# Both diagonals of the matmul array in an RWKV-7 scan: half of the heads on the other diagonal, units that write pairs of PSUM banks, sample states two at a time

## The chip, the cores and the metric

The kernel runs on one core of a Trainium2 chip, as one program. The metric is the device time of one execution in microseconds (us), taken from three runs. The core has a matmul engine (TensorE, PE in the profile, with its weight loads as PEld), three engines for elementwise work (VectorE or DVE, ScalarE or ACT, GpSimd or POOL) and a sync engine (SyncE or SP) that issues most DMAs. Matmuls read their operands from the on-chip memory SBUF and write into PSUM, which here is eight banks of 128 partitions x 512 float32. TensorE is an array of 128 rows x 128 columns. A matmul of 64 rows x 64 columns uses one quarter of it, and the four quarters are called tiles here. Two tiles that share neither rows nor columns form a diagonal.

## The reference, cut to what matters

One inference step of a four-layer trunk, for a prompt of 256 tokens and for 8 samples of 4 new tokens each. Layers 0 and 3 mix tokens with RWKV-7; 16 heads of width 64 each carry a 64 x 64 state S, which is stepped token by token:

```python
def _rwkv7_scan(r, w, k, v, kk, a, S0):
    def step(S, inp):
        r_t, w_t, k_t, v_t, kk_t, a_t = inp
        sa = jnp.einsum('bhvk,bhk->bhv', S, kk_t)
        S = (S * w_t[:, :, None, :] - sa[..., None] * (kk_t * a_t)[:, :, None, :]
             + v_t[..., None] * k_t[:, :, None, :])
        return S, jnp.einsum('bhvk,bhk->bhv', S, r_t)
```

Afterwards the output o is normalised per head, a bonus term sum(r*k*r_k)*v is added, the result is gated, and it is multiplied by the 1024 x 1024 matrix rwkv_w_o. The prompt starts from a zero state, the samples from states that come from memory, and all final states are outputs.

## The kernel before, in words

The other layers, the projections and the FFNs are large float32 matmuls and take most of the time; the change does not touch them. What it touches is the scan of layers 0 and 3, written for the prompt in chunks of 64 tokens (four chunks, n = 0 to 3). The 16 heads are stored two by two: index c (0 to 7) and half hh (partitions 0 to 63 or 64 to 127). For each chunk and head a 64 x 64 triangular matrix is inverted, then the chunks are chained through the state.

The order is written out by hand. `invert64(j, r, ...)` (L684) inverts chunks 2r and 2r+1 together. It first makes two Gram products a chunk (L695), then does five doubling levels in `levels64`. A level is a product E per chunk (L722: 16 matmuls), which VectorE masks, and a pair of products T per chunk (L734 and L737: 32 matmuls; 16 in the last level), which VectorE adds onto the inverse and its transpose. Between these steps `unit(between)` takes one unit of other work of the scan from a generator: `first_fill` beside chunks 0 and 1, `second_fill` beside chunks 2 and 3. After both, `last_fill` runs alone. The units come from

- `prepare(j, n)`: products of a chunk and transposes of V, K, B (L858, L872, L886);
- `chain(j, n)`: right-hand side (L906, L918), solve (L942), the state read (L930), the state update (L956, L959), the output (L974, L978);
- `sample_begin` and `sample_pair(j, m)`, m = 0 to 3: the samples' states for two values of c, brought in by POOL's DMA queue, transposed (L1077), read (L1093 to L1144), updated (L1156, L1160), transposed back (L1171) and sent out by DMAs that ACT issues (L2124);
- `bonus` (L795), `post(j, n)` (L811, L820: matmuls of 128 rows x 128 columns with 512 columns streamed) and `last_state` (L834).

ACT and DVE walk the same units in the same order and copy or combine what PE left in PSUM. Each wait stands in the instruction stream of its engine, so an engine that waits holds up everything behind it. `woven` and the yields "pair" and "last" let a unit of this kind mix its matmuls with those of a T step.

All these matmuls use one 64 x 64 (or smaller) tile. In a unit, head hh reads the rows of half hh and writes the columns of the other half (`TOK[hh]`), or, in E, T and the solve, of the same half. So the matmuls of one unit use one diagonal of the array, and alternate between its two tiles. A float32 matmul leaves two matmul records and two weight loads in the trace. Outside the scan, `rwo` (the product with rwkv_w_o, first record L537) follows; its weights are split into w_hi by ACT (L1744) and w_lo by DVE (L2519), in slabs of 128 x 2048, the first of them inside `last_fill`.

PSUM is eight banks, bk[0] to bk[7]: E and T use 2 and 3, the chain 4 and 5, the other units take 0, 1, 6 and 7 in rotation (`spare()`). An output of one unit fills one bank (512 columns) and is drained by one instruction.

## Time and profile before

| | |
|---|---|
| runs | 2283.25, 2259.02, 2259.79 us; median 2259.79 |
| profiled execution: span | 2273.9 us, mean granted TensorE clock 0.936 |
| its own time | 2283.25 us: the only run long enough for that span; 9.35 us lie outside it |
| PE busy / DVE / ACT / POOL | 91% / 65% / 43% / 24% of the span |
| scan of layer 0 | 163.9 to 349.3 us (first matmul of rwo), 185.4 us |
| scan of layer 3 | 1811.7 to 1994.7 us, 183.0 us |

The two scans are 16% of the span. Each falls into three stages, which the texts below call stage 1 (`invert64(j, 0)` with `first_fill`), stage 2 (`invert64(j, 1)` with `second_fill`) and stage 3 (`last_fill`, to the first matmul of rwo). In layer 0 they end at 227.8, 305.3 and 349.3 us, in layer 3 at 1871.3, 1947.9 and 1994.7 us. A row of a timeline gives the start, the time from the first start to the last end of so many like instructions, and in square brackets what ended an idle time of the engine before it. "issue" there means that the engine waited for nothing that the profile shows.

### The profile page before, as it was taken

The page shows a single profiled execution, that of the slowest core. Times are in us where ns is not written, and L with a number is a line of the kernel's source. Part 1 is how long each engine was busy: PE and PEld are TensorE (multiplying, and loading weights), DVE is VectorE, ACT ScalarE, POOL GpSimd, SP SyncE. Part 2 cuts the span into 40 slices and gives each one's busy share as a digit, 9 for nine tenths or more (in the row PEclk, how much of TensorE's full clock was granted, in tenths as well). Part 3 has the DMA queues.
Part 4 walks back from the last instruction along what each step waited for, and adds up shares of the span by engine and source line. Part 5 has one row for each costly group of instructions (what it writes and reads, how often), then busy time and mean ns, then how long its engine had stood idle before and what let it go on. Part 6 is the DMA issues. An engine that isn't in the chain of part 4 may idle for free.

```text
span 2273.9 us, 54683 instructions
## 1 busy us (share of the span) xinstructions
PE 2061.1 (91%) x23459; PEld 1896.9 (83%) x23459; DVE 1483.2 (65%) x2211; ACT 977.8 (43%) x1660; POOL 546.5 (24%) x934
## 2 busy tenths in 40 slices
PE   4999987999999787899989798899979899879998
PEld 3898876999878775899979777899958888679997
DVE  3685464897367556499645674899367755548963
ACT  2551134554456503455535433555346411345553
POOL 7000000453024111046201450266000200004530
PEclk9899998999989978899999887999979899989999
DMA  3430113454424413255535253354424201224552
GB/s 91 145 124 22 32 34 110 149 167 161 132 88 136 120 56 91 81 163 166 166 120 159 90 168 102 111 167 161 137 90 155 77 22 32 62 82 156 163 165 85
DMA packets 272112, 257.77 MB, mean 113 GB/s; under 512 B 30708, under 2 KB 267222, under 8 KB 271870
## 3 DMA queue, kind: packets, MB, share of 16 engines
q1 hardware_dynamic: 221472, 219.49, 30.1%
q10 hardware_dynamic: 45870, 20.44, 3.4%
q0 software_dynamic: 4528, 14.33, 2.3%
q8 instruction: 186, 3.05, 0.6%
q14 instruction: 56, 0.46, 0.1%
HBM read 235.69 MB, written 18.54 MB: 112 GB/s over the span
## 4 chain that ended last, share of the span: by engine, by line
PE 54%; DVE 6%; ACT 3%; issue 2%; ACTq 1%; POOL 0%; DVEq 0%; POOLq 0%
PE wide L537 7%; PE wide L539 7%; PE wide L538 7%; PE bank L537 7%; PE bank L539 6%; PE bank L538 6%; DVE arena L2519 3%; PE wide L548 2%; PE wide L737 1%; PE wide L722 1%; PE wide L734 1%; ACT arena L1744 1%; DVE arena L2516 1%; PE bank L488 1%; PE wide L488 1%
## 5 line engine op out<-in xcount | busy, mean ns | idle before, releaser
L2519 DVE TENSOR_TENSOR w_lo<-ring,w_hi 128x2048 fp32r<-128x2048 f32 (+1 forms) x208 | 477.6, 2297 | 323.7 <-ACT w_hi L1744 309.0
L537 PE MATMUL wide<-arena_rounded,w_hi 128*128 128x288 f32 x1632 | 498.2, 305 | 50.5 <-DVE arena_rounded L2519 34.2
L538 PE MATMUL wide<-arena_rounded,w_hi 128*128 128x288 f32 x1632 | 490.8, 301 | 0.0
L537 PE MATMUL bank<-arena_rounded,w_hi 128*128 128x288 f32 x1632 | 490.0, 300 | 0.0
L539 PE MATMUL wide<-arena_rounded,w_lo 128*128 128x288 f32 x1632 | 489.7, 300 | 0.0
L538 PE MATMUL bank<-arena_rounded,w_hi 128*128 128x288 f32 x1632 | 485.0, 297 | 0.0
L539 PE MATMUL bank<-arena_rounded,w_lo 128*128 128x288 f32 x1632 | 483.8, 296 | 0.0
L1744 ACT ACTIVATE w_hi<-ring 128x2048 fp32r<-128x2048 f32 (+1 forms) x208 | 391.6, 1884 | 141.4 <-PE bank L539 71.4
L537 PEld LDWEIGHTS wide<-arena_rounded,w_hi 128*128 128x128 f32 x1632 | 315.8, 194 | 63.7 <-issue 40.4
L2516 DVE SCALAR_TENSOR_TENSOR arena<-arena,pv 128x304 f32<-128x304 f32 (+2 forms) x512 | 302.1, 599 | 24.9 <-ACT arena L1744 9.4
L538 PEld LDWEIGHTS wide<-arena_rounded,w_hi 128*128 128x128 f32 x1632 | 316.3, 194 | 0.4
L539 PEld LDWEIGHTS wide<-arena_rounded,w_lo 128*128 128x128 f32 x1632 | 316.4, 194 | 0.0
L538 PEld LDWEIGHTS bank<-arena_rounded,w_hi 128*128 128x128 f32 x1632 | 310.3, 190 | 0.6
L537 PEld LDWEIGHTS bank<-arena_rounded,w_hi 128*128 128x128 f32 x1632 | 310.0, 190 | 0.9
L539 PEld LDWEIGHTS bank<-arena_rounded,w_lo 128*128 128x128 f32 x1632 | 310.7, 190 | 0.0
L1744 ACT ACTIVATE arena<-wide 128x32 f32<-128x32 f32 (+4 forms) x347 | 109.6, 346 | 376.4 <-PE wide L539 198.0
L1744 ACT ACTIVATE arena<-bank 128x32 f32<-128x32 f32 (+4 forms) x292 | 84.1, 323 | 277.9 <-PE bank L539 142.2
L3593 POOL COPY arena<-arena 128x16 f32<-128x16 f32 (+1 forms) x200 | 156.9, 785 | 182.8 <-DVE arena L2516 169.3
L2519 DVE TENSOR_TENSOR arena<-arena 128x256 f32<-128x256 f32 (+6 forms) x326 | 176.1, 565 | 33.8 <-ACT arena L1744 28.8
L1744 ACT ACTIVATE arena<-arena 128x288 f32<-128x288 f32 (+4 forms) x329 | 171.3, 549 | 57.8 <-DVE arena L2516 36.1
L2516 DVE SCALAR_TENSOR_TENSOR arena<-arena,pv,rstd 128x288 f32<-128x288 f32 x128 | 63.4, 511 | 109.5 <-ACT rstd L1744 109.5
L3602 POOL COPY arena<-arena 128x2 f32<-128x2 f32 (+1 forms) x200 | 90.1, 450 | 168.9 <-ACT arena L1744 162.6
(486 smaller groups left out, 2717.2 us busy)
## 6 DMA issues: line engine op xcount, KB each, us to landing
ring<-in_ffn_w_up SPq DMA_DIRECT2D x88, 1024.0 KB, 5.1
ring<-in_ffn_w_down SPq DMA_DIRECT2D x32, 896.0 KB, 4.7
ring<-in_rwkv_w_rkv SPq DMA_DIRECT2D x24, 1024.0 KB, 5.1
ring<-in_ffn_w_down SPq DMA_DIRECT2D x16, 1024.0 KB, 5.1
ring<-in_gdn_w_in SPq DMA_DIRECT2D x16, 1024.0 KB, 5.7
ring<-in_hgrn_w_in SPq DMA_DIRECT2D x16, 1024.0 KB, 5.5
ring<-in_rwkv_w_o SPq DMA_DIRECT2D x8, 1024.0 KB, 5.2
sraw<-in_state_rwkv_wkv POOLq DMA_DIRECT2D x32, 128.0 KB, 3.0
```

The lines of the kernel that those rows point to most:

```text
L488: mm = nc.tensor.matmul(bk[b][0:m, 0:T], w(k, q), rhs(k), start=(k == 0), stop=(k == nk - 1))
L537: nc.tensor.matmul(out, wh, xh, start=first, stop=False)
L538: nc.tensor.matmul(out, wh, xl, start=False, stop=False)
L539: return nc.tensor.matmul(out, wl, xh, start=False, stop=last)
L548: mm = nc.tensor.matmul(bk[b][:, 0:T], ones[:, :], src[:, c, :], start=(c == 0), stop=(c == KC - 1))
L722: mm = nc.tensor.matmul(bk[b][rows, c * 64:c * 64 + 64], LT[g][rows, c, :], TF[g][rows, c, :], start=True, stop=True)
L734: nc.tensor.matmul(bk[b][rows, c * 32:c * 32 + 32].rearrange("p (b t) -> p b t", t=h), tt_[g][rows, c, :], halves(EL[g][rows, c, :], h, 0) ...
L1744: return nc.scalar.activation(out, in_, f, bias=bias, scale=scale)
L2516: return V.scalar_tensor_tensor(out=out, in0=a, scalar=s, in1=b, op0=o0, op1=o1)
L2519: return V.tensor_tensor(out, a, b, op)
L3593: G.tensor_copy(s[:, :, 0:lead], hv[:, :, :, c]).then_inc(signal("hist_in"), 1)
L3602: G.tensor_copy(lv[:, 0, :, c], ext[:, NPR:NPR + lead])
```

## The change: what it does

The heads with c of 4 and more are put on the other diagonal. `token_rows(c)`, `solver_rows(c, hh)` and `place(c, hh)` say where a head's rows are now, and the order `HEADS` makes any four consecutive matmuls of a unit use all four tiles. A unit's outputs go to two banks, bk[b] for one diagonal's part and bk[b+1] for the other; three such pairs rotate (`two_banks`), `one_bank` takes half of a pair for small units, and the chain has the pair 6, 7. The two names bank0 and bank1 are gone, since wide0 to wide3 are the eight banks.

Units become larger and fewer. `prepare` has four units instead of six, `chain` three instead of up to six (solve, state read, update and output are one unit), `sample_pair` seven instead of eleven: both values of c are transposed, read, updated and sent together, with operations on 128 x 1024 in place of two on 128 x 512. ACT then issues four output DMAs one after the other instead of two and two. The number of units offered beside the levels drops from 34 to 26 in `first_fill` and from 50 to 34 in `second_fill`; each `invert64` has places for 32.

`invert64` makes a third Gram product, so that VectorE can mask the start of the inverse straight from PSUM: 16 more matmuls a chunk, 64 more a scan (2479 before, 2543 now). By stage the program's matmuls are 941, 1140 and 398 before, and 973, 1172 and 398 now. All other products keep their number and shape. The diff, cut to its core:

```diff
-        bank = [ctx.enter_context(nc.psum_tensor(f"bank{i}", [P, 512], F32)) for i in range(2)]
-        wide = [ctx.enter_context(nc.psum_tensor(f"wide{i}", [P, 1024], F32)) for i in range(3)]
-
-        bk = [bank[0][:, :], bank[1][:, :]] + [wide[i // 2][:, (i % 2) * 512:(i % 2 + 1) * 512] for i in range(6)]
+        wide = [ctx.enter_context(nc.psum_tensor(f"wide{i}", [P, 1024], F32)) for i in range(4)]
+
+        bk = [wide[i // 2][:, (i % 2) * 512:(i % 2 + 1) * 512] for i in range(8)]
...
+        HEADS = [(i + 4 * e, hh) for i in range(4) for e in range(2) for hh in range(2)]
+
+        def token_rows(c):
+
+            return HALF[c // 4]
+
+        def solver_rows(c, hh):
+
+            return HALF[hh ^ (c // 4)]
+
+        def place(c, hh):
+
+            return 4 * hh + c % 4
+
+        def sample_rows(p, hh):
+
+            return HALF[hh ^ p]
...
+            def two_banks():
+
+                b = state["next"] % 3 * 2
+                state["next"] += 1
+                if state["half"] == b + 1:
+                    state["half"] = None
+                return b
+
+            def one_bank():
+
+                if state["half"] is None:
+                    b = two_banks()
+                    state["half"] = b + 1
+                    return b
+                b = state["half"]
+                state["half"] = None
+                return b
+
+            def wait_both(b):
+
+                for e in range(2):
+                    pe.wait_ge(*freed(b + e))
...
             def invert64(j, r, between):
 
                 B_ = S[1]
                 for g in range(2):
                     n = 2 * r + g
-                    for q in range(2):
-                        b = spare() if q else 2 + g
-                        pe.wait_ge(*freed(b))
-                        for c in range(KC):
-                            for hh, rows in enumerate(HALF):
-                                w, x = B_[rows, c, chunk(n)], AR[rows, 0, c, chunk(n)]
-                                mm = nc.tensor.matmul(bk[b][TOK[hh], c * 64:c * 64 + 64], w if q == 0 else x,
-                                                      x if q == 0 else w, start=True, stop=True)
+                    b = two_banks()
+                    wait_both(b)
+                    for c, hh in HEADS:
+                        rows, at = HALF[hh], c % 4 * 64
+                        w, x = B_[rows, c, chunk(n)], AR[rows, 0, c, chunk(n)]
+                        nc.tensor.matmul(bk[b + hh][token_rows(c), at:at + 64], w, x, start=True, stop=True)
+                        mm = nc.tensor.matmul(bk[b + hh][token_rows(c), 256 + at:320 + at], x, w, start=True, stop=True)
+                    mm.then_inc(filled["vector"], 1)
+                    result("vector", b, b + 1)
+                    b = two_banks()
+                    wait_both(b)
+                    for c, hh in HEADS:
+                        rows, at = HALF[hh], c % 4 * 64
+                        mm = nc.tensor.matmul(bk[b + hh][solver_rows(c, hh), at:at + 64], B_[rows, c, chunk(n)],
+                                              AR[rows, 0, c, chunk(n)], start=True, stop=True)
+                    mm.then_inc(filled["vector"], 1)
+                    result("vector", b, b + 1)
+                    unit(between)
+                levels(j, r, between)
...
+                    for g in range(2):
+                        if l == 1:
+                            pe.wait_ge(sem("inverse_begun"), after(pe, "inverse_begun"))
+                        else:
+                            pe.wait_ge(drained["vector"], kt[g] + 1)
+                        b = two_banks()
+                        wait_both(b)
+                        for c, hh in HEADS:
+                            rows, k, at = token_rows(c), place(c, hh), c % 4 * 64
+                            mm = nc.tensor.matmul(bk[b + hh][solver_rows(c, hh), at:at + 64], LT[g][rows, k, :], TF[g][rows, k, :],
+                                                  start=True, stop=True)
                         mm.then_inc(filled["vector"], 1)
-                        result("vector", b)
-                    unit(between)
-                levels64([TT[2 * r], TT[2 * r + 1]], [("inverse", j, 2 * r), ("inverse", j, 2 * r + 1)], between, True)
-
-            def unit(between):
-
-                while next(between, "end") in ("pair", "last"):
+                        ke[g] = result("vector", b, b + 1)
+                        unit(between)
+                    for g in range(2):
+                        pe.wait_ge(drained["vector"], ke[g] + 1)
+                        b = two_banks()
+                        wait_both(b)
+                        T_ = TT[2 * r + g]
+                        for i in range(4):
+                            quad = [(i + 4 * e, hh) for hh in range(2) for e in range(2)]
+                            if l < CH_LEVELS - 1:
+                                for c, hh in quad:
+                                    rows, k, at = solver_rows(c, hh), place(c, hh), c % 4 * 32
+                                    nc.tensor.matmul(bk[b + hh][token_rows(c), at:at + 32].rearrange("p (b t) -> p b t", t=h),
+                                                     T_[rows, k, :], halves(EL[g][rows, k, :], h, 0), start=True, stop=True)
+                            for c, hh in quad:
+                                rows, k = solver_rows(c, hh), place(c, hh)
+                                mm = nc.tensor.matmul(bk[b][rows, 128 + k * 32:160 + k * 32].rearrange("p (b t) -> p b t", t=h),
+                                                      EL[g][rows, k, :], halves(T_[rows, k, :], h, 1), start=True, stop=True)
+                            if i == 1:
+                                unit(between)
+                        mm.then_inc(filled["vector"], 1)
+                        kt[g] = mark["inverse", j, 2 * r + g] = result("vector", b, b + 1)
+                        unit(between)
...
+                k_us = result("scalar", 6, 7)
                 if n:
-                    pe.wait_ge(*freed(5))
-
-                    def read_state(c):
+                    o = two_banks()
+                    wait_both(o)
+                    for c in (0, 4, 1, 5, 2, 6, 3, 7):
                         for rows in HALF:
-                            last_mm["mm"] = nc.tensor.matmul(bk[5][rows, c * 64:c * 64 + 64], s0[rows, c, :], AR[rows, 1, c, chunk(n)],
-                                                             start=(c == 0), stop=False)
-
-                    yield from woven(read_state, KC)
-                    last_mm["mm"].then_inc(signal("state_read"), 1)
+                            mm = nc.tensor.matmul(bk[o + c // 4][rows, c % 4 * 64:c % 4 * 64 + 64], s0[rows, c, :],
+                                                  AR[rows, 1, c, chunk(n)], start=(c % 4 == 0), stop=False)
+                    mm.then_inc(signal("state_read"), 1)
...
+                hear_state_out()
+                move_both(sout[:, :].rearrange("p (e f) -> p e f", e=2), 512)
                     for hh in range(2):
                         act.dma_start(OUT["sample_wkv"][j, :, 2 * (2 * m + p) + hh].rearrange("b v k -> v b k"),
-                                      sou[p][TOK[hh]].rearrange("v (b k) -> v b k", b=NB)).then_inc(sem("sample_state_out"), 16)
-                    state["out"] += 32
-                    yield
+                                      sou[p][sample_rows(p, hh)].rearrange("v (b k) -> v b k", b=NB)).then_inc(sem("sample_state_out"), 16)
+                state["out"] += 64
+                yield
```

The prediction speaks of three places. The first is TensorE in the second `invert64` of layer 0, two T steps with chain(0) in between (L734 and L737 before are L786 and L790 now; L956, L959, L974, L978 are L1007, L1010, L1023, L1027). Before:

```order
L734 MATMUL wide<-ysb,arena 64x32 [waits drained_by_vector]
L734 MATMUL wide<-ysb,arena 64x32
L737 MATMUL wide<-arena,ysb 64x32 x2
L734 MATMUL wide<-ysb,arena 64x32 x2
L737 MATMUL wide<-arena,ysb 64x32 x2
L734 MATMUL wide<-ysb,arena 64x32 x2
L737 MATMUL wide<-arena,ysb 64x32 x2
L734 MATMUL wide<-ysb,arena 64x32 x2
L737 MATMUL wide<-arena,ysb 64x32 x2
L956 MATMUL wide<-ring 64x64 [waits drained_by_vector,drained_by_scalar]
```

Now:

```order
L786 MATMUL wide<-ysb,arena 64x32 [waits drained_by_vector]
L786 MATMUL wide<-ysb,arena 64x32 x3
L790 MATMUL wide<-arena,ysb 64x32 x4
L786 MATMUL wide<-ysb,arena 64x32 x4
L790 MATMUL wide<-arena,ysb 64x32 x4
L1007 MATMUL wide<-ring 64x64 [waits drained_by_vector,drained_by_scalar]
```

The number of matmuls is the same (16 in the half of a T step that is seen here); what was alternated in twos on one diagonal is alternated in fours over all four tiles.

The second place is ACT at the end of `last_fill` (`sout` holds the samples' states on their way out, `tm` there takes the solved values of chunk 3, `w_hi` is the first slab of rwo). Before:

```order
L1744 ACTIVATE sout<-wide 128x512 [waits filled_for_scalar,sample_state_out,norm_rstd]
L2124 DMA out_sample_wkv<-sout 64x8x64 [waits drained_by_scalar]
L2124 DMA out_sample_wkv<-sout 64x8x64
L1744 ACTIVATE sout<-bank 128x512 [waits filled_for_scalar]
L2124 DMA out_sample_wkv<-sout 64x8x64 [waits drained_by_scalar]
L2124 DMA out_sample_wkv<-sout 64x8x64
L1744 ACTIVATE w_hi<-ring 128x2048 [waits filled_for_scalar,weights_landed0]
L1744 ACTIVATE tm<-wide 128x512 [waits filled_for_scalar]
```

Now:

```order
L1752 ACTIVATE sout<-wide 128x1024 [waits filled_for_scalar,sample_state_out,norm_rstd]
L2139 DMA out_sample_wkv<-sout 64x8x64 [waits drained_by_scalar]
L2139 DMA out_sample_wkv<-sout 64x8x64 x3
L1752 ACTIVATE tm<-wide 128x512 [waits filled_for_scalar]
L1752 ACTIVATE arena<-wide 128x8x64 [waits filled_for_scalar,drained_by_scalar]
L1752 ACTIVATE w_hi<-ring 128x2048 [waits filled_for_scalar,weights_landed0,drained_by_scalar]
```

The copy of the solved values and the copy of chunk 3's output (arena, 128x8x64) now stand ahead of w_hi.

The third place is DVE at the same end (the rows of `arena` and `arena_rounded` at 128x8x64 are `post(2)`, those at 128x8x32 the samples' part, `tm` the new state). Before:

```order
L2519 TENSOR_TENSOR arena<-arena 128x8x64 [waits norm_rstd,sample_state_new]
L2519 TENSOR_TENSOR arena<-arena,pv 128x8x64 [waits norm_free]
L2519 TENSOR_TENSOR arena<-arena 128x8x64 [waits vector_chain] x2
L2856 CAST arena_rounded<-arena 128x8x64 [waits vector_chain]
L2519 TENSOR_TENSOR arena_rounded<-arena,arena_rounded 128x8x64 [waits vector_chain]
L2519 TENSOR_TENSOR w_lo<-ring,w_hi 128x2048 [waits hi_ready]
L2516 SCALAR_TENSOR_TENSOR arena<-bank,arena 128x8x32 [waits filled_for_vector]
L2519 TENSOR_TENSOR tm<-tm,wide 128x512 [waits filled_for_vector,drained_by_vector]
L2519 TENSOR_TENSOR tm<-tm,cen 128x512 [waits drained_by_vector]
L2519 TENSOR_TENSOR arena<-arena 128x8x32 [waits norm_rstd,state_ready]
```

Now:

```order
L2534 TENSOR_TENSOR tm<-tm,wide 128x512 [waits filled_for_vector,sample_state_new]
L2534 TENSOR_TENSOR tm<-tm,cen 128x512 [waits drained_by_vector]
L2534 TENSOR_TENSOR w_lo<-ring,w_hi 128x2048 [waits hi_ready,state_ready]
L2534 TENSOR_TENSOR arena<-arena 128x8x64 [waits norm_rstd]
L2534 TENSOR_TENSOR arena<-arena,pv 128x8x64 [waits norm_free]
L2534 TENSOR_TENSOR arena<-arena 128x8x64 [waits vector_chain] x2
L2903 CAST arena_rounded<-arena 128x8x64 [waits vector_chain]
L2534 TENSOR_TENSOR arena_rounded<-arena,arena_rounded 128x8x64 [waits vector_chain]
L2531 SCALAR_TENSOR_TENSOR arena<-wide,arena 128x8x32 [waits filled_for_vector]
L2534 TENSOR_TENSOR arena<-arena 128x8x32 [waits norm_rstd,drained_by_vector]
```

The state update has moved ahead of w_lo, and the five operations of post(2) behind it; the subtraction for the samples' part (128x8x32) now stands directly ahead of the operation that waits for its norm.

## Rows read from the trace of the kernel before

**Rows 1.** The page: engines, clock by slices, instruction queue (packets, MB, share).

```profile
PE 2061.1 (91%) x23459; PEld 1896.9 (83%) x23459; DVE 1483.2 (65%) x2211; ACT 977.8 (43%) x1660; POOL 546.5 (24%) x934
...
PEclk9899998999989978899999887999979899989999
...
q8 instruction: 186, 3.05, 0.6%
```

**Rows 2.** Windows: us; PE, PEld, DVE, ACT, POOL busy (instructions); clock; DMA share; GB/s.

```profile
163.90:227.80 63.90, 60.99 (x1880) 52.49 (x1880) 37.39 (x71) 7.02 (x14) 2.73 (x4) 0.92 0.08 20
227.80:305.30 77.50, 73.81 (x2278) 65.34 (x2280) 41.00 (x75) 16.03 (x31) 5.45 (x8) 1.00 0.13 31
305.30:349.30 44.00, 31.71 (x809) 25.43 (x804) 25.45 (x42) 17.56 (x28) 0.96 (x1) 0.92 0.27 77
1811.70:1871.30 59.60, 56.74 (x1883) 49.56 (x1885) 37.30 (x70) 7.03 (x14) 2.75 (x4) 1.00 0.09 22
1871.30:1947.90 76.60, 73.14 (x2278) 64.74 (x2275) 40.94 (x75) 15.96 (x31) 5.43 (x8) 1.00 0.13 31
1947.90:1994.70 46.80, 33.27 (x812) 26.39 (x807) 25.54 (x42) 17.62 (x28) 0.96 (x1) 0.89 0.26 72
206.00:216.00 10.00, 10.00 (x153) 7.65 (x154) 3.40 (x9) 0.22 (x1) 0.00 (x0) 0.50 0.01 3
```

**Rows 3.** Timeline of PE: units on four tiles, on one diagonal, and a gap.

```profile
171.00 1.10 PE L1029 MATMUL bank<-ident,arena 64*32 64x64 f32 x64
...
1813.69 1.02 PE L999 MATMUL wide<-arena 64*32 64x32 f32 x96
1814.64 2.08 PE L695 MATMUL wide<-arena 64*64 64x64 f32 x64
1816.65 0.53 PE L1013 MATMUL bank<-arena 64*32 64x64 f32 x21
1817.63 0.41 PE L1013 MATMUL bank<-arena 64*32 64x64 f32 x11 [0.45 <-issue]
```

**Rows 4.** Timeline of PE where two units on different diagonals meet, layer 0.

```profile
247.97 0.22 PE L858 MATMUL bank<-arena 64*64 64x64 f32 x1
247.98 0.22 PE L722 MATMUL wide<-arena 64*64 64x64 f32 x1
247.98 0.22 PE L858 MATMUL bank<-arena 64*64 64x64 f32 x1
```

**Rows 5.** Timeline of PE: four idle times inside steps of the levels, layer 3.

```profile
1843.87 0.30 PE L737 MATMUL wide<-arena,ysb 64*64 64x32 f32 x4 [0.43 <-issue]
...
1847.34 0.24 PE L734 MATMUL wide<-ysb,arena 64*64 64x32 f32 x1 [0.21 <-issue]
...
1851.28 0.27 PE L722 MATMUL wide<-arena 64*64 64x64 f32 x2 [0.22 <-issue]
...
1855.30 0.19 PE L737 MATMUL wide<-arena,ysb 64*64 64x32 f32 x1 [0.15 <-issue]
```

**Rows 6.** Timeline of ACT at the end of last_fill, layer 3.

```profile
1969.61 1.29 ACTq L2124 DMA_DIRECT2D out_sample_wkv<-sout  x2
...
1972.96 1.91 ACT L1744 ACTIVATE w_hi<-ring 128x2048 fp32r<-128x2048 f32 x1 [1.42 <-issue]
1974.78 0.58 ACT L1744 ACTIVATE tm<-wide 128x512 f32<-128x512 f32 x1
```

**Rows 7.** Timeline of DVE at the end of last_fill, layer 3.

```profile
1974.91 2.29 DVE L2519 TENSOR_TENSOR w_lo<-ring,w_hi 128x2048 fp32r<-128x2048 f32 x1 [1.72 <-ACT w_hi L1744]
...
1979.93 0.69 DVE L2519 TENSOR_TENSOR tm<-tm,cen 128x512 f32<-128x512 f32 x1
...
1990.59 0.69 DVE L2519 TENSOR_TENSOR arena<-arena 128x512 f32<-128x512 f32 x1 [5.35 <-ACT arena L1744]
```

**Rows 8.** Timeline of PE at the end of last_fill, layer 3.

```profile
1975.41 0.48 PE L956 MATMUL wide<-ring 64*64 64x64 f32 x4 [3.65 <-ACT tm L1744]
...
1994.70 0.61 PE L537 MATMUL wide<-arena_rounded,w_hi 128*128 128x288 f32 x1 [7.27 <-DVE arena_rounded L2519]
```

541 lines of the change are left out of this document (258 added, 283 removed).

## The prediction, as it was put on record

> **What bounds the kernel now.** I read the page first, for the clock and the share of each engine, and then windows over the two scans, since the change touches nothing else: 185.4 us in layer 0 and 183.0 us in layer 3. PE is busy in 95% of stages 1 and 2 and in about 71% of stage 3; DVE has 37 and 41 us of work in stages 1 and 2 [rows 2]. So PE sets the pace. The question is which part of PE.
>
> The first answer is the array. On one diagonal 64 records of the Gram products take 2.08 us; without the last record's own time of about 0.2 us that is 29 ns a record. Units that already use four tiles pack closer: 64 records in 1.10 us (14 ns each), 96 smaller ones in 1.02 us (9 ns) [rows 3]. Where an E step and a `prepare` unit on the other diagonal meet, records start in pairs within 0.01 us, then again 0.05 us later [rows 4]. So four tiles do run at once, and by the array alone the dense stages could lose half of their time.
>
> The second answer speaks against that. PE stops inside steps where nothing is to be waited for: "issue" ends idle times at 1843.87, 1847.34, 1851.28 and 1855.30 us, in the middle of E or T steps [rows 5]. They are 3.47, 3.94 and 4.02 us apart, 3.81 in the mean. The page shows a queue named instruction with 186 packets of 16.4 KB (3.05 MB), against 46918 matmul and load records [rows 1]: 252 a packet, thus 126 matmul records. 126 records at 29 ns are 3.65 us, just under the distance of the gaps. I read this so: PE's instructions come in blocks of 126 records, and a new block can follow the last no faster than about every 3.5 to 4 us. One block tells the array from the supply. Before the gap at 1817.63 us there are 21 records of L1013, 64 of L695 and 41 of L999 [rows 3]: 0.6 + 1.9 + 0.4 = 2.9 us of array work, from about 1814.15 us on. The next record still came only 3.5 us after that start.
>
> So one diagonal's pace and the supply's pace nearly coincide. Taking away the first leaves the second.
>
> **The change, by stage.** The program's matmuls times two records, divided by 126, give blocks: before 14.9, 18.1 and 6.3 for the three stages, after 15.4, 18.6 and 6.3 (the third Gram product adds half a block to each `invert64`). The unknown is the time per block with four tiles. Bounds: 3.81 us (mean of the gaps, nothing gained) and 3.2 us (an estimate: the smallest distance, 3.47, less the 0.2 to 0.3 us by which a faster start of the block may call for the next sooner; no row shows it). I take 3.65, the mean of 3.5 (the block with little array work, which is nearest to the new kind) and 3.81.
>
> Stage 1. Layer 3 now spends 59.6 us [rows 2], 2.8 us over 14.9 blocks of 3.81 us; that rest is waits on DVE, whose number of operations stays. After: 15.4 x 3.65 + 2.8 = 59.0, a gain of 0.6. Layer 0 takes 63.9 us [rows 2], among other things because the clock is at its lower level, 1.2 GHz (0.50), from 206 to 216 us [rows 2], right after units whose matmuls stream 8 columns (L1105). At that level a four-tile step lasts about what one diagonal lasts at 2.4 GHz, which the supply allows for, so I take 59.0 there too: 4.9 gained.
>
> Stage 2. 76.6 us [rows 2] are 7.6 over 18.1 x 3.81. Part of that are 512-column matmuls and array time over the supply's, and part are waits on ACT and DVE, which stay; I keep 4. After: 18.6 x 3.65 + 4 = 71.9, a gain of 4.7 in layer 3 and 5.6 in layer 0 (from 77.5).
>
> The larger operations on DVE and ACT (128 x 1024 for two of 128 x 512, one mask from PSUM instead of one from SBUF) hold the same elements; I cost them at nothing, hidden behind PE, with 37 and 41 us of DVE in stages of 59 and 72. If that cover went, DVE would be the next bound (second rival). The longer wait for four DMA issues on ACT (1.29 us per two [rows 6]) holds back the unit's successors by one issue pair; in stages 1 and 2 PE has levels to go on with. The three rotating pairs instead of four single banks, and the two PSUM waits per unit, I also cost at nothing for that reason; the worst of it is in the third rival.
>
> Stage 3. There is no level beside it, and order counts. Now ACT issues two and two DMAs, does w_hi (1.91 us) and only then copies the solved values, at 1974.78 us [rows 6]; PE waits 3.65 us for it [rows 8]. In the new order w_hi comes after, so the state update can end some 2 to 3.5 us sooner than at 1980.6 us [rows 7] (1.9 for w_hi, the rest from four tiles). But DVE then has more to do in line. Now 14.1 us pass from there to the first matmul of rwo at 1994.70 [rows 7, 8]. After: w_lo 2.3 [rows 7]; the five operations of post(2), 4.1 like those of post(3) from 1990.59 us on [rows 7, 8]; the samples' part, whose norm's round through ACT and PE is no longer covered, about 5 (half the size of post(3)'s round and operations, 5.35 + 4.1 [rows 7]); then 0.7, about 4 of waiting and 4.1 for post(3). That is 20.2, or 6.1 more, less the 2 to 3.5: I take 3 us slower. Bounds: 0 (the gain of four tiles before that point covers it) and 6.
>
> **Sum.** Layer 3: -0.6 - 4.7 + 3 = -2.3. Layer 0: -4.9 - 5.6 + 3 = -7.5. Together -9.8 us against the profiled execution of 2283.25 us, thus 2273.5. That execution is 23.5 us above the median of the runs, 2259.79; I take the same difference there: **2250 us**. The bounds of a block move it by 0.16 x 68 blocks = +11 and -0.45 x 68 = -31 us, those of stage 3 by -6 and +6.
>
> **Rivals.** First, the supply moves with the array: a block whose first records go faster calls for the next one sooner, and 3.2 us become possible. Against it: the block of 2.9 us of array work still took 3.5 [rows 3, 5]. It gives 2250 - 31 = 2219, say 2215 with an easier stage 3.
>
> Second, the supply is not a limit at all, and the gaps are something that shrinks with the rest. For it: 64 and 96 records at 14 and 9 ns went through without a stop [rows 3], and the visible gaps are only 0.15 to 0.45 us each. Then DVE bounds: 37 and 41 us of work [rows 2], with the PE steps that it must wait for about a quarter more, 46 and 51. That gives 13.6 + 25.6 - 3 in layer 3 and 17.9 + 26.5 - 3 in layer 0, 78 us in all: 2180. The Trainium skill, "Runtime: NRT & Kernel Launch", section "Instruction fetch mechanics", says that instructions are fetched ahead in blocks of 16 KiB, and that this is hidden because the sequencer dispatches more slowly than blocks arrive; by that rule this rival would be the case. The packet size and the count per packet agree with the page; the idle times in the middle of steps do not look hidden.
>
> Third, slower. PE's blocks come no faster than 4.02 us, the largest distance [rows 5], because a unit on four tiles now waits twice (two banks, three pairs) and the fetch adds to each wait instead of passing under it; and stage 3 loses its full 6. Stages: 15.4 x 4.02 + 2.8 = 64.7 and 18.6 x 4.02 + 4 = 78.8, so in layer 3 +5.1 + 2.2 + 6 and in layer 0 +0.8 + 1.3 + 6, 21 us; ACT's doubled issues ahead of the copies add 1.3 us in each of the three earlier sample units, 8 in the two layers: 2289. It decides from 3.97 us a block on with such a stage 3. For it: two of the three distances are 3.94 and more. Against it: those blocks held 3.65 us of array work of their own.
>
> Fourth, the tiles do not overlap as written (weight loads in line), and the kernel only pays 128 more Gram records at 29 ns a scan, 3.7 us, and stage 3: 2260 + 13 = 2273. Rows 3 and 4 speak against it.
>
> **Chances.** Forecast 0.62, first rival 0.15, second 0.11, third 0.09, fourth 0.03. A change of 1%, 22.6 us, is about what a measurement of this kernel can tell from none. The forecast's own range, 2235 to 2266, reaches past 1% faster with about 0.05. So faster: 0.05 + 0.15 + 0.11 = 0.31; slower 0.09; same 0.60. The range leaves out the second rival and the third (0.20) and holds the rest: 2208 to 2274.
>
> **What would show it.** Right: in stages 1 and 2 of the new profile PE's idle time ends by "issue" far more often, at distances of 3.5 to 4 us, while its busy time falls to about half; stages of 59 and 72 us; at the end of stage 3 DVE in one unbroken line from w_lo to rwo. Wrong: stages near 46 and 51 us with PE waiting for DVE (second rival), gaps 3.2 us apart (first), or PE's idle time ended by ACT's copies after the DMA issues (third).

## The result, and the profile after

The change makes the kernel slower. Its median is 2315.06 us (2298.81 to 2324.99, four runs) against 2261.82 us (2259.02 to 2283.25, four runs) for the kernel before: a ratio of 1.0184, 95% interval 1.0140 to 1.0228. The forecast was 2250 us. The profiled execution of after took 2324.99 us, with a span of 2323.3 us and a mean granted clock of 0.905.

The page, with the lines that answer to [rows 1]:

```profile
PE 2044.7 (88%) x23715; PEld 1867.0 (80%) x23715; DVE 1477.9 (64%) x2179; ACT 973.4 (42%) x1628; POOL 554.5 (24%) x934
...
PEclk9898787999979879899999888999989887789999
```

PE is busy for 16 us less although it has 256 records more, and the clock is lower where the scans lie: slices 4 to 7 read 8, 7, 8, 7 (before 9, 9, 9, 8), slices 32 to 36 read 8, 8, 7, 7, 8 (before 8, 9, 9, 9, 8). The windows of the stages, in the columns and the order of [rows 2] (layer 0, then layer 3), and two stretches of stage 2 of layer 0:

```profile
162.10:232.20 70.10, 56.34 (x1949) 45.32 (x1949) 36.28 (x65) 7.03 (x11) 2.73 (x4) 0.85 0.08 19
232.20:319.10 86.90, 70.74 (x2351) 58.05 (x2351) 40.74 (x69) 14.36 (x23) 5.45 (x8) 0.80 0.12 28
319.10:372.90 53.80, 31.44 (x811) 23.23 (x800) 24.08 (x38) 16.99 (x24) 1.06 (x1) 0.67 0.22 63
1833.70:1904.50 70.80, 58.74 (x1950) 47.32 (x1951) 35.78 (x64) 7.10 (x11) 2.74 (x4) 0.81 0.08 18
1904.50:1989.40 84.90, 71.82 (x2345) 60.49 (x2347) 40.63 (x69) 14.31 (x23) 5.41 (x8) 0.78 0.12 28
1989.40:2044.30 54.90, 29.04 (x813) 21.25 (x803) 24.14 (x38) 17.04 (x24) 0.96 (x1) 0.75 0.22 61
276.00:293.00 17.00, 16.42 (x307) 12.43 (x303) 3.52 (x7) 3.70 (x7) 2.62 (x4) 0.50 0.17 44
233.80:250.20 16.40, 10.41 (x504) 9.65 (x504) 8.31 (x14) 2.50 (x4) 2.72 (x4) 1.00 0.14 36
```

All six stages are longer. The scans take 210.8 and 210.6 us, 25.4 and 27.6 more than before; the sum, 53 us, is the difference of the medians. (The two spans differ by 49.4 us, so the rest of them differs by 4 us the other way.) Stages 1 and 2 grew from 277.6 to 312.7 us over both layers, stage 3 from 90.8 to 108.7.

Read the clock column as a share of time. The clock rows of these traces hold only two levels, 0.5 and 1.0, so a clock of 0.80 means 40% of the stretch at 1.2 GHz. So stages 1 and 2 of after spend about 21 + 35 + 27 + 37 = 120 us at 1.2 GHz, those of before about 10 us, all in stage 1 of layer 0. The last two rows show what that looks like. At 2.4 GHz PE is busy for 63% of the time and gets through 504 records in 16.4 us, 4.1 us per 126. At 1.2 GHz it is busy for 97% and gets through 307 in 17.0 us, 7.0 us per 126. Cut into pieces of 2 us, the four stages hold 162 us at full clock with 5893 records (3.46 us per 126, busy about 74%) and 98 us at half clock with 2121 records (5.8 us per 126); in before, the pieces at full clock give 3.7 us per 126. Part of this contrast is the kind of work: the slow stretches also hold the 512-column matmuls.

Idle times of PE in the full-clock stretch, from its timeline:

```profile
226.06 0.28 PE L953 MATMUL wide<-ident,arena 64*64 64x64 f32 x3 [0.64 <-issue]
...
237.69 0.27 PE L738 MATMUL wide<-arena 64*64 64x64 f32 x1 [1.57 <-issue]
241.74 0.39 PE L771 MATMUL wide<-arena 64*64 64x64 f32 x10 [1.47 <-issue]
246.30 0.81 PE L1124 MATMUL wide<-arena,sst 64*64 64x8 f32 x22 [1.43 <-issue]
```

Between the first and the second of these rows lie two more such gaps, so the distances are 3.94, 3.84, 3.85 and 4.05 us, then 4.56. The gaps of [rows 3] and [rows 5] were 0.15 to 0.45 us long, 3.5 to 4 us apart; here they are up to 1.57 us. The queues' view of the 24.2 us from 226.0 us on (packets, MB, share of the DMA engines) has six packets of instructions, one for each of the six gaps there:

```profile
q8 instruction: 6, 0.10, 1.7%
```

PE's longest wait for DVE in stage 1 of layer 3, and its longest for instructions (us in all, times, longest):

```profile
PE wide L737 <- DVE nu L2534: 2.7, 1, 2.7
PE wide L786 <- issue: 2.0, 2, 1.4
```

Summed over the timeline's rows, idle time of PE that DVE or ACT ends rose from about 2 to 7 us in each stage 1 and from about 2 to 8 us in each stage 2; that ended by "issue" rose from below 2 to 5 or 6 and from about 2 to between 4 and 9. Over the four stages these idle times sum to 30 us (DVE and ACT) and 25 us ("issue"), where before had 7 and 7. The wait at L737 is the second chunk's Gram product. It starts when DVE is done with its first operation on `nu`, which reads what the samples' unit in between wrote, so it waits for DVE to work off the units before it. A fourth pair of banks leaves this wait at 2.7 us in this layer (`four_pairs`, below).

The end of stage 3 in layer 3, ACT, DVE and PE (to be read against [rows 6 to 8]):

```profile
2012.50 1.02 ACT L1752 ACTIVATE sout<-wide 128x1024 f32<-128x1024 f32 x1 [1.49 <-PE wide L1181]
2013.56 3.18 ACTq L2139 DMA_DIRECT2D out_sample_wkv<-sout  x4
2016.78 0.60 ACT L1752 ACTIVATE tm<-wide 128x512 f32<-128x512 f32 x1 [3.25 <-issue]
...
2021.56 1.91 ACT L1752 ACTIVATE w_hi<-ring 128x2048 fp32r<-128x2048 f32 x1
```

```profile
2019.56 0.69 DVE L2534 TENSOR_TENSOR tm<-tm,wide 128x512 f32<-128x512 f32 x1 [8.42 <-PE wide L1010]
2020.28 0.69 DVE L2534 TENSOR_TENSOR tm<-tm,cen 128x512 f32<-128x512 f32 x1
2023.57 2.29 DVE L2534 TENSOR_TENSOR w_lo<-ring,w_hi 128x2048 fp32r<-128x2048 f32 x1 [2.60 <-ACT w_hi L1752]
...
2032.95 0.42 DVE L2534 TENSOR_TENSOR arena<-arena 128x256 f32<-128x256 f32 x1 [2.78 <-ACT arena L1752]
...
2040.22 0.69 DVE L2534 TENSOR_TENSOR arena<-arena 128x512 f32<-128x512 f32 x1 [4.08 <-ACT arena L1752]
```

```profile
2017.43 0.49 PE L1007 MATMUL wide<-ring 64*64 64x64 f32 x8 [3.69 <-ACT tm L1752]
...
2044.33 0.61 PE L557 MATMUL wide<-arena_rounded,w_hi 128*128 128x288 f32 x1 [5.73 <-DVE arena_rounded L2534]
```

PE still waits 3.69 us for the copy of the solved values: ACT no longer does w_hi first, but it issues four DMAs (3.18 us) first. DVE sits idle for 8.42 us until the state update, with post(2) already possible, and has everything else in line behind it: from the update's end at 2020.97 us to rwo at 2044.33 us are 23.4 us, where before had 14.1.

### The profile page after: what moved, and what is told of

Same layout as the page of the kernel before. It is cut to its first block, busy times and chain, and to the rows that moved or that the text cites. A ratio compares the mean times of both kernels' runs of the same rounds, so it can differ in the third digit from the quotient of the medians.

```text
span 2323.3 us, 55135 instructions
## 1 busy us (share of the span) xinstructions
PE 2044.7 (88%) x23715; PEld 1867.0 (80%) x23715; DVE 1477.9 (64%) x2179; ACT 973.4 (42%) x1628; POOL 554.5 (24%) x934
## 4 chain that ended last, share of the span: by engine, by line
PE 53%; DVE 6%; ACT 3%; issue 2%; ACTq 1%; POOL 0%; DVEq 0%; POOLq 0%
PE wide L557 13%; PE wide L558 13%; PE wide L559 13%; DVE arena L2534 3%; PE wide L568 2%; PE wide L508 2%; ACT arena L1752 1%; DVE arena L2531 1%; PE wide L790 1%; ACT w_hi L1752 1%; PE wide L830 1%; DVE w_lo L2534 1%; PE wide L771 0%; PE wide L827 0%; PE wide L815 0%
## 5 line engine op out<-in xcount | busy, mean ns | idle before, releaser
L557 PE MATMUL wide<-arena_rounded,w_hi 128*128 128x288 f32 x3264 | 987.3, 302 | 48.2 <-DVE arena_rounded L2534 31.9
L558 PE MATMUL wide<-arena_rounded,w_hi 128*128 128x288 f32 x3264 | 975.6, 299 | 0.0
L559 PE MATMUL wide<-arena_rounded,w_lo 128*128 128x288 f32 x3264 | 973.1, 298 | 0.0
L557 PEld LDWEIGHTS wide<-arena_rounded,w_hi 128*128 128x128 f32 x3264 | 625.5, 192 | 63.2 <-issue 39.8
L558 PEld LDWEIGHTS wide<-arena_rounded,w_hi 128*128 128x128 f32 x3264 | 626.1, 192 | 1.1
L559 PEld LDWEIGHTS wide<-arena_rounded,w_lo 128*128 128x128 f32 x3264 | 626.7, 192 | 0.0
L1752 ACT ACTIVATE arena<-wide 128x256 f32<-128x256 f32 (+5 forms) x639 | 194.1, 337 | 656.7 <-PE wide L559 339.7
L568 PE MATMUL wide<-arena,ones 128*128 128x288 f32 x256 | 84.3, 477 | 25.9 <-ACT arena L1752 25.6
L2538 DVE TENSOR_SCALAR arena<-arena,pv 128x304 f32<-128x304 f32 (+1 forms) x194 | 74.1, 382 | 40.0 <-ACT arena L1752 35.3
L568 PEld LDWEIGHTS wide<-arena,ones 128*128 128x128 f32 x256 | 54.1, 224 | 47.4 <-issue 27.4
L2534 DVE TENSOR_TENSOR arena<-arena,wide 128x256 f32<-128x256 f32 (+1 forms) x110 | 48.1, 467 | 66.6 <-PE wide L790 49.6
L3611 POOL TENSOR_TENSOR arena_rounded<-arena,arena_rounded 128x288 fp32r<-128x288 f32 x88 | 80.4, 934 | 11.2 <-ACT arena_rounded L1752 8.3
```

The costliest lines, as they stand in the source:

```text
L557: nc.tensor.matmul(out, wh, xh, start=first, stop=False)
L558: nc.tensor.matmul(out, wh, xl, start=False, stop=False)
L559: return nc.tensor.matmul(out, wl, xh, start=False, stop=last)
L568: mm = nc.tensor.matmul(bk[b][:, 0:T], ones[:, :], src[:, c, :], start=(c == 0), stop=(c == KC - 1))
L1752: return nc.scalar.activation(out, in_, f, bias=bias, scale=scale)
L2534: return V.tensor_tensor(out, a, b, op)
```

## The experiments

The kernel before ran beside each of them on the same chip, with medians of 2265.65 us (7 runs: `one_diagonal` to `tail_fill`), 2268.42 (22: `wide_products` to `before_tail`) and 2269.76 (13: the last two). Intervals are 95%; windows have the columns of [rows 2].

**one_diagonal.** After, with its heads in an order in which only two tiles work at a time; larger units, bank pairs and the third Gram product remain. In E, in the first T product and in the first two Gram products the two tiles share rows or columns of the array, so not every unit is on a diagonal as in before.

```diff
-        HEADS = [(i + 4 * e, hh) for i in range(4) for e in range(2) for hh in range(2)]
+        HEADS = [(i + 4 * e, hh) for e in range(2) for i in range(4) for hh in range(2)]
...
-                        for i in range(4):
-                            quad = [(i + 4 * e, hh) for hh in range(2) for e in range(2)]
+                        for e, i in [(e, i) for e in range(2) for i in range(4)]:
+                            quad = [(i + 4 * e, hh) for hh in range(2)]
```

> The changed kernel with only the order of its matmuls undone: within each unit first the heads of one diagonal, then those of the other, so that two tiles work at a time instead of four. Units, bank pairs, waits and the order of units stay. Theory 1 (instruction blocks of 126 records come no faster than every 3.85 us, so four tiles only put gaps between short bursts, and the lower clock that follows is what makes the changed kernel slower than before): PE is busy again, the half-clock time in stages 1 and 2 falls from 20 to 37 us each to under 15, stages of about 62 and 77 us, total 2270 to 2290. Theory 2 (the larger units, bank pairs and doubled waits make PE, DVE and ACT wait for each other): no gain, since array time is added; 2315 to 2330.

Measured: 2351.14 us, ratio 1.0388 (1.0359 to 1.0417). Both expectations failed: the time did not come back, and it rose above the 2330 us that the second allowed. Windows of stages 1 and 2:

```profile
155.60:226.60 71.00, 64.41 (x1948) 56.04 (x1948) 36.41 (x65) 7.04 (x11) 2.71 (x4) 0.88 0.07 18
226.60:317.00 90.40, 82.47 (x2342) 73.50 (x2340) 42.18 (x71) 14.44 (x23) 5.42 (x8) 0.85 0.11 27
1834.60:1905.10 70.50, 63.16 (x1946) 54.23 (x1947) 35.91 (x64) 7.08 (x11) 2.75 (x4) 0.90 0.08 18
1905.10:2004.40 99.30, 92.57 (x2346) 81.59 (x2345) 41.56 (x70) 14.32 (x23) 5.43 (x8) 0.74 0.10 24
```

Two things follow. Four tiles do help inside the new units: without them the kernel is 36 us slower still by the medians (32 us if each is taken against the kernel before on its own chip). And the larger units lose time and bring the clock down even with two tiles at a time: stages 1 and 2 of [rows 2] were 63.9, 77.5, 59.6 and 76.6 us at 0.92, 1.00, 1.00 and 1.00. The stops for instructions are not needed for that. In these four stages "issue" ends only 3 us of PE's idle time, DVE and ACT 25 us, and yet 109 us ran at 1.2 GHz.

**wide_fill.** After, with 40 matmuls that nobody reads (128 x 128 weights, 512 columns; 42 us of PE work), one before each T step's wait for DVE, so that PE has something to do there.

```diff
                     for g in range(2):
-                        pe.wait_ge(drained["vector"], ke[g] + 1)
                         b = two_banks()
                         wait_both(b)
+                        nc.tensor.matmul(bk[b][:, 0:512].rearrange("p (c t) -> p c t", c=8), bones[:, :], S[1][:, 0:8, chunk(2 * r + g)],
+                                         start=True, stop=True)
+                        pe.wait_ge(drained["vector"], ke[g] + 1)
```

> The changed kernel plus 40 matmuls that nobody reads: before the wait of each T step one matmul of 128 rows x 128 columns x 512 streamed columns, written into the bank that the step then overwrites (two records, 1.05 us each at 2.4 GHz, 42 us in all). Theory 1 (PE stops for instructions, then runs at half clock): the added work sits where PE stands still, costs almost no instructions and keeps the clock up; half-clock time in stages 1 and 2 under 10 us each, stages 62 and 76, total 2280 to 2300, faster than the changed kernel in spite of more work. Theory 2 (waits between engines): the added time lies on the path, 2335 to 2357.

Measured: 2319.56 us, ratio 1.0238 (1.0203 to 1.0274), between the two expectations.

```profile
162.80:235.20 72.40, 62.96 (x1966) 45.04 (x1966) 36.27 (x65) 7.09 (x11) 2.71 (x4) 0.91 0.07 18
235.20:316.50 81.30, 68.34 (x2369) 51.93 (x2369) 40.71 (x69) 14.32 (x23) 5.44 (x8) 0.98 0.12 30
1830.90:1904.40 73.50, 64.69 (x1966) 46.32 (x1967) 35.75 (x64) 7.09 (x11) 2.75 (x4) 0.88 0.07 18
1904.40:1989.60 85.20, 72.03 (x2373) 53.47 (x2373) 40.69 (x69) 14.37 (x23) 5.43 (x8) 0.94 0.12 28
```

The median is 4.5 us above that of after (0.7 us if each is taken against the kernel before on its own chip), and the four stages sum to 312.4 us, as in after (312.7), with 42 us more of work in them. Time at 1.2 GHz fell from 120 to 44 us. So the added work was paid for by idle time that it filled and by the clock; which of the two gave how much, this run does not tell.

**tail_order.** After, with the end of stage 3 ordered anew: on all engines chain 3's solve comes one unit later against the samples' steps, w_hi stands behind the copies that PE waits for, and w_lo in the wait of post(3).

```diff
                 k_rs = result("scalar", 6, 7)
                 yield "unit"
+                if n == 3:
+                    yield "unit"
...
                     yield from sample_pair(3)
-                    split_lo(plan.index(("rwo", j, 0)))
-                    yield
                     yield from post(j, NCH)
 
                 yield from in_turn(chunks(), samples_then_post())
-                yield from in_turn(post(j, 3), last_state())
+                last = post(j, 3)
+                next(last)
+                split_lo(plan.index(("rwo", j, 0)))
+                yield from last
```

> The changed kernel with another order at the end of last_fill: one empty unit more in chain(3), so that post(2)'s five operations on DVE come before the state update again; the samples' norm right behind the samples; w_hi on ACT behind chain 3's copies; w_lo on DVE while post(3) waits for its norm. Theory 1 (stage 3 is longer because DVE's work was put in line behind the state update): from the state update to the first matmul of rwo about 14 us instead of 23.4, stage 3 shorter by 8 to 10 us, total 2295 to 2300. Rival (stage 3 is longer because of the lower clock): under 3 us per scan, 2309 to 2315.

Measured: 2293.54 us, ratio 1.0118 (1.0079 to 1.0156), 21.5 us below after and in line with the first expectation. Stage 3:

```profile
318.50:363.80 45.30, 28.65 (x814) 21.68 (x805) 24.13 (x38) 17.04 (x24) 0.96 (x1) 0.79 0.27 74
1972.80:2017.40 44.60, 27.52 (x810) 20.61 (x799) 24.29 (x38) 16.99 (x24) 0.96 (x1) 0.85 0.26 76
```

The same work takes 45.3 and 44.6 us in place of 53.8 and 54.9. Stage 3's loss was the order of the line on DVE and ACT, as expected; its clock, 0.79 and 0.85, stayed below that of before, so the lower clock is not what had made it longer.

**tail_fill.** The edits of `tail_order` and `wide_fill` together.

> Both of the last two edits. Theory 1: the two gains are in different stages and add up, 2255 to 2280, level with the kernel before. Theory 2: the tail's gain less 20 to 40 us: 2315 to 2340.

Measured: 2302.87 us, ratio 1.0174 (1.0130 to 1.0218), between the two expectations. Stage 3 stayed near 45 us and stages 1 and 2 summed to 322 us: the two edits act in their own stages. The fills raised the median by 9.3 us here and by 4.5 us in `wide_fill`, which the runs' spread does not tell apart.

**wide_products.** After, with half as many matmuls in the levels, each over twice the columns: the same columns stream through the array, but two heads share one head's weights, so the inverse is made of other products.

```diff
-                        for c, hh in HEADS:
+                        for c, hh in [x for x in HEADS if x[0] % 2 == 0]:
                             rows, k, at = token_rows(c), place(c, hh), c % 4 * 64
-                            mm = nc.tensor.matmul(bk[b + hh][solver_rows(c, hh), at:at + 64], LT[g][rows, k, :], TF[g][rows, k, :],
-                                                  start=True, stop=True)
+                            mm = nc.tensor.matmul(bk[b + hh][solver_rows(c, hh), at:at + 128], LT[g][rows, k, :],
+                                                  TFf[g][rows, k * 64:k * 64 + 128], start=True, stop=True)
...
```

> The changed kernel, but in the levels one matmul of 128 streamed columns stands for two of 64 (E) and one of 64 for two of 32 (T): the second head's columns go through the first head's weights, so the inverse is wrong; columns, banks, waits and all work of DVE and ACT stay. 448 records fewer in each of stages 1 and 2, or 3.55 instruction blocks. If PE's instructions come in blocks no faster than every 3.85 us, each of these stages loses about 13.7 us, 55 in all, and more if the clock then falls less: 2245 to 2270. If waits between the engines (banks, DVE's steps) set the stages, nearly nothing goes: 2305 to 2320.

Measured: 2269.56 us, ratio 1.0009 (0.9981 to 1.0037), 45 us below after (52 us if each is taken against the kernel before on its own chip). Stage 1 in both layers:

```profile
161.40:218.70 57.30, 43.57 (x1498) 32.65 (x1499) 36.24 (x65) 7.05 (x11) 2.73 (x4) 0.94 0.09 22
...
1802.70:1859.50 56.80, 45.85 (x1501) 35.42 (x1503) 35.74 (x64) 7.13 (x11) 2.75 (x4) 0.88 0.09 22
```

Stage 2 took 74.3 and 73.2 us. The number of columns alone does not set the time, then. But this run does not tell what does, for three things changed at once. PE's idle time ended by "issue" fell from 25 to 12 us in the four stages (that ended by DVE or ACT rose from 30 to 44); the clock rose (about 55 us at 1.2 GHz in place of 120); and records of 32 columns became half as many of 64, which by `before_wide` shortens the array's own time where only two tiles work.

**before_wide.** The same edit in before (16 matmuls of an E step become 8 of 128 columns, T likewise).

```diff
-                        for c in range(KC):
+                        for c in range(0, KC, 2 if woven else 1):
+                            w = 2 if woven else 1
                             for rows in HALF:
-                                mm = nc.tensor.matmul(bk[b][rows, c * 64:c * 64 + 64], LT[g][rows, c, :], TF[g][rows, c, :],
+                                mm = nc.tensor.matmul(bk[b][rows, c * 64:(c + w) * 64], LT[g][rows, c, :],
+                                                      flat3(TF[g])[rows, c * 64:(c + w) * 64],
                                                       start=True, stop=True)
...
```

> The same edit in the kernel before (448 records fewer in each of stages 1 and 2; the inverse is wrong). There one diagonal's array time nearly equals the blocks' time: 896 records at 29 ns become 448 at about 51 (128 columns on one diagonal), so the array keeps 23 of 26 us a stage. If the array limits it, 3 to 5 us a stage, the gaps included: 2240 to 2252. If instruction blocks alone limit it, 13 us a stage: 2205 to 2215.

Measured: 2223.14 us, ratio 0.9794 (0.9746 to 0.9843), 45 us below before and between the two expectations.

```profile
154.00:205.20 51.20, 48.46 (x1436) 40.68 (x1438) 37.27 (x71) 7.02 (x14) 2.73 (x4) 1.00 0.10 24
205.20:272.00 66.80, 63.80 (x1835) 55.27 (x1832) 41.02 (x75) 15.99 (x31) 5.44 (x8) 1.00 0.14 35
```

The rows are those of layer 0; layer 3 takes 50.8 and 67.1 us. The clock is 1.00 in all four stages, with PE busy for 95%. Layer 3 had full clock before as well: its two stages went from 59.6 + 76.6 us [rows 2] to 117.9, 18.3 us less for 896 records that are gone. That looks like the price of instructions, 2.6 us for 126 records, but the array's own pace explains it. Two T products next to each other, in before (32 columns a record) and here (64 columns, half as many records):

```profile
1822.57 0.28 PE L737 MATMUL wide<-arena,ysb 64*64 64x32 f32 x4
1822.68 0.28 PE L734 MATMUL wide<-ysb,arena 64*64 64x32 f32 x4
...
1785.04 0.28 PE L741 MATMUL wide<-ysb,arena 64*64 64x64 f32 x4
1785.16 0.28 PE L744 MATMUL wide<-arena,ysb 64*64 64x64 f32 x4
```

Four records take 0.11 to 0.12 us either way, 29 ns each. On one diagonal a record of 32 columns lasts as long as one of 64, so T loses 288 records of 29 ns in a stage, 8.4 us. An E step gains almost nothing (32 records in 1.15 us become 16 of 128 columns in 1.09), 0.6 us a stage. Together that is 9.0 us (an estimate from these rows); measured in layer 3 are 8.8 and 9.5. The expectation had put the array's part at 3 to 5 us a stage, because it let every record that is left last nearly twice as long; T's do not. The stops for instructions can hold little of the gain: in before "issue" ended 1.8 and 1.5 us of idle time in these stages.

**four_pairs.** `tail_order`, with all four pairs of banks in rotation in stage 1 (the chain's pair is not yet in use there).

```diff
-                b = state["next"] % 3 * 2
+                b = state["next"] % state["pairs"] * 2
...
+                state["pairs"] = 4
                 invert64(j, 0, first_fill(j))
+                state["pairs"] = 3
```

> tail_order plus four rotating pairs of banks instead of three in stage 1, where the chain's pair is idle. If the rotation makes PE wait for DVE (2.7 us ahead of the second Gram product of stage 1 in both layers), that wait goes and DVE's share of PE's idle time in stage 1 falls from 6 to 8 us to 4 to 5: 2285 to 2290. If these waits sit in time that the instruction supply would take anyway: 2292 to 2296.

Measured: 2289.07 us, ratio 1.0099 (1.0065 to 1.0134). PE's waits for DVE in stage 1 fell from 7.4 and 6.1 (`tail_order`) to 2.4 and 4.5 us, yet the stages stayed at 68.8 and 70.1 us: idle times ended by "issue" rose from 4.9 and 5.1 to 7.7 and 6.6 us. The 4.5 us below `tail_order` are within the runs' spread. A wait that is taken away there comes back, mostly, as waiting for instructions, and the clock did not rise (0.80 in layer 0, against 0.85 in `tail_order`).

**pairs_fill.** `four_pairs` with fills of 256 columns (21 us of PE work).

> four_pairs (which has tail_order's end) plus, ahead of the wait of each T step, one matmul of 128 rows x 128 columns x 256 streamed columns that nobody reads (40 in all, 0.53 us each at 2.4 GHz, 21 us). If the time at 1.2 GHz in stages 1 and 2 (110 us in four_pairs) follows from PE standing still and costs what blocks at that clock cost over others, that time falls below 70 us and the total does not rise: 2275 to 2289. If the added work lies on the path: 2300 to 2312.

Measured: 2295.36 us, ratio 1.0118 (1.0068 to 1.0168), between the expectations: the time at 1.2 GHz halved (110 to 58 us), and the total did not fall.

**cured.** `pairs_fill` with the levels of `wide_products`: waits, order, clock and instructions eased at once.

> pairs_fill with wide_products' levels (half as many instructions for the same columns, a wrong inverse): the four-tile kernel with its supply eased, its tail reordered, the pair of banks added and PE kept busy. If the supply was what took the gain, the four-tile units now show it against before_wide: stages 1 and 2 at about 46 and 60 us against 51 and 67, total near 2200. If waits for DVE between the steps hold it too (37 to 41 us of DVE work a stage in line with the steps): stages 53 and 69, total 2225 to 2245.

Measured: 2260.85 us, ratio 0.9952 (0.9926 to 0.9978). Both expectations were too low: the one that held if the supply had taken the gain by 61 us, the other by 16. Stages 1 and 2:

```profile
161.60:215.70 54.10, 48.60 (x1520) 35.86 (x1521) 36.24 (x65) 7.05 (x11) 2.73 (x4) 0.97 0.09 23
215.70:298.00 82.30, 66.63 (x1921) 49.72 (x1919) 40.70 (x69) 14.32 (x23) 5.45 (x8) 0.85 0.12 29
1799.20:1862.70 63.50, 54.06 (x1518) 39.62 (x1519) 35.74 (x64) 7.11 (x11) 2.75 (x4) 0.87 0.08 20
1862.70:1936.40 73.70, 59.63 (x1921) 44.84 (x1920) 40.63 (x69) 14.30 (x23) 5.42 (x8) 0.95 0.13 32
```

They sum to 273.6 us, with 21 us of fills in them, where `before_wide` has 235.9; `wide_products`, which has no fills, has 261.6. So with the supply eased the four-tile units are still slower than one diagonal: 51 us of `cured` run at 1.2 GHz, and idle times that DVE or ACT ends sum to 27 us (11 in `before_wide`).

The same instructions run in both layers, so pairs of stages give a price of the clock. Stage 1 with 13 us more at 1.2 GHz takes 9.4 us more, stage 2 with 17 us more takes 8.6: 0.7 and 0.5 us for each. Other such pairs: 0.4 in stage 1 of before ([rows 2]: 4.3 us for 10.2) and in stage 2 of `one_diagonal` (8.9 for 24.5), `four_pairs` (4.5 for 10.6) and `tail_fill` (4.3 for 10.3); the small differences in after and `wide_products` show none. The fills give much the same, as an estimate: if those of `wide_fill` cost their whole 42 us, 75 us less at 1.2 GHz gave them back, 0.6 for each; in `pairs_fill` 52 us less gave back 21 us and the 3 us by which the stages are shorter than in `four_pairs`, 0.5 for each.

**before_tail.** Before, with only the lesson of `tail_order`: w_hi behind the copies, w_lo in the wait of post(3), and the last state's DMA issues behind the norm.

```diff
                     yield from sample_pair(j, 3)
-                    first = plan.index(("rwo", j, 0))
-                    assert hi_slot(first) == 0
-                    split_hi(first)
                     yield
                     yield from post(j, NCH)
 
                 yield from in_turn(chunks(), samples_then_post())
+                first = plan.index(("rwo", j, 0))
+                assert hi_slot(first) == 0
+                split_hi(first)
                 yield from in_turn(post(j, 3), last_state(j))
...
```

> The kernel before with the end of last_fill reordered: w_hi on ACT behind chain 3's copies, w_lo on DVE while post(3) waits for its norm, the state's output DMAs behind that norm. If ACT's order sets the end of stage 3 there (3.65 us of PE's wait for the solved values, w_hi 1.9 and the DMA issues 1.3 to 2.3 us ahead of what is waited for), 3 to 4 us a scan: 2253 to 2258. If another chain takes over: 2260 to 2265.

Measured: 2260.26 us against 2268.42, ratio 0.9958 (0.9925 to 0.9991), where the second expectation had it: the one version with all of the scan's work that beats both kernels, by 0.4%. Stage 3 is 39.7 us in both layers (44.0 and 46.8 in [rows 2]), and PE's wait for the solved values falls from the 3.65 us of [rows 8] to 1.80:

```profile
1957.26 0.33 PE L956 MATMUL wide<-ring 64*64 64x64 f32 x4 [1.80 <-ACT tm L1744]
```

## Why the prediction was wrong

Of the 65 us between forecast and measurement stages 1 and 2 hold 51 and stage 3 holds 12.

**The supply of instructions: right as a bound, but not the whole of it.** In the stretch shown the gaps lie 3.84 to 4.05 us apart, and once 4.56, and PE's busy time fell (not to half, but to 63% there and 74% over the stretches at full clock). At full clock 126 records of after took 3.46 us with all waits in them, between the 3.65 taken and the 3.2 given as the lower bound. The second rival, and with it the rule of the Trainium skill, "Runtime: NRT & Kernel Launch", section "Instruction fetch mechanics", that fetches are hidden, do not hold here: the gaps of up to 1.57 us each go with one packet of instructions. But over the four stages such stops sum to 25 us, and waits for DVE and ACT to 30. And `before_wide`, meant to tell supply from array in the kernel before, gained what the array's own pace gives; it is no evidence for the supply.

Nor had the array half of its time to give. The text on the change has all four tiles in any four consecutive matmuls of a unit. That is not so for T's second product (L790): it reads and writes the same half in every head, so it stays on one diagonal. In after's last level it stands alone, at full clock:

```profile
230.13 2.21 PE L790 MATMUL wide<-arena,ysb 64*64 64x32 f32 x64
```

These 64 records take 32 ns each, where the 32 of an E step below take 15.

**The clock in stages 1 and 2: the step that failed.** The prediction costed 1.2 GHz at nothing, with the sentence "At that level a four-tile step lasts about what one diagonal lasts at 2.4 GHz, which the supply allows for", and it had no term for the clock falling more often. For an E step the first half of the sentence is right, as the timeline of after shows:

```profile
1857.34 1.13 PE L771 MATMUL wide<-arena 64*64 64x64 f32 x32
1860.16 0.69 PE L771 MATMUL wide<-arena 64*64 64x64 f32 x32
1860.79 1.12 PE L884 MATMUL wide<-arena,bones 128*128 128x512 f32 x2
```

The 32 records take 0.69 us at 2.4 GHz and 1.13 at 1.2, and (1.13 - 0.22) / 31 is 29 ns, one diagonal's pace of [rows 3] at 2.4. But the stages hold other units, and those have no such reserve:

```profile
280.13 3.48 PE L1124 MATMUL wide<-arena,sst 64*64 64x8 f32 x62
...
289.09 2.07 PE L907 MATMUL wide<-arena,bones 128*128 128x512 f32 x2
```

At 1.2 GHz 62 records of 8 columns take 3.48 us, 54 ns from start to start, against 29 ns in the row at 246.30 us (22 in 0.81 us, one lasting 0.2). Two of 512 columns take 2.07 us, against 1.12 us at 2.4 GHz in the row at 1860.79. A block takes 7.0 us in the slow stretch above. Stages 1 and 2 came to 312.7 us against 261.8 forecast, 51 more. At the 0.4 to 0.7 us for each us at 1.2 GHz that the larger pairs of stages give, 120 us of it are worth 48 to 84 us; so the clock can carry the whole excess. Without it 229 to 265 us would be left, with the forecast's 261.8 near the upper end. This is worked out from pairs, not shown by a run in which the clock alone was changed.

**What brings the clock down: open.** In before and `before_wide` PE is busy for 95% at full clock and the clock stays up almost throughout; in after it is busy for 74% at full clock and the clock falls again and again; fills brought it back up (`wide_fill`, 120 to 44 us). That suggests that PE's standing still is what counts, but the other runs do not fall into that order. `one_diagonal` is busy for 90% at full clock and ran 109 us at 1.2 GHz; `wide_fill` is busy for 85% and ran 44. Waits for DVE and ACT alone do not order them either: they sum to 25 us in `one_diagonal` and to 44 in `wide_products`, which ran 55 us at 1.2 GHz. What is shown is that the larger units bring the clock down without the stops of the supply (`one_diagonal`), and that wide unread matmuls between them bring it back.

**Waits in stages 1 and 2: costed at nothing, and not nothing.** Idle time of PE ended by DVE or ACT rose by 5 to 7 us a stage. The prediction kept 2.8 and 4 us of waits. `four_pairs` says that taking such waits away in stage 1 gained little by itself, since PE then waits for its next block.

**Stage 3: right in direction, too small.** Forecast +3 us each, with 6 as the bound; measured +9.8 and +8.1. The chain from the state update to rwo was forecast at 20.2 us and took 23.4. The norms' rounds, 2.78 and 4.08 us of waiting, had been counted, and came out about as forecast; what was left out is the 2.60 us that DVE waits for w_hi, which ACT now does behind its copies. DVE's line from w_lo to rwo, which was to be unbroken, has the two other waits in it. And the gain of 2 to 3.5 us ahead of it did not come: PE waits 3.69 us for the solved values, as before, now behind four DMA issues. `tail_order` brought stage 3 back to 45.3 and 44.6 us.

**The rivals.** The first fell: in the four stages no two gaps that lie 126 records apart are closer than 3.76 us, where it wanted 3.2. The third came out on the right side, and two of its three parts were there: stage 3 lost more than its 6 us, and ACT's issues stood ahead of the copies. But its deciding point, blocks of 4.02 us throughout, was not what happened: 3.46 at full clock and 5.8 at half. (By its own sum it would decide from 3.92 us a block on, not 3.97.) The fourth fell: if tiles did not overlap, `one_diagonal` would not be 36 us slower than after.
